# A step of group B computes the scores of both its chunks directly behind the first batch of transposes

**Trace summary.** How to read it: one execution, slowest core, us unless ns; L and a number is a source line. 1 busy time by engine, 2 the same in 40 slices (tenths; PEclk the granted TensorE clock), 3 DMA queues, 4 the chain that set the end, 5 groups by cost and what they waited for, 6 DMA issues and landing times.

```text
span 2000.0 us, 36519 instructions
## 1 busy us (share of the span) xinstructions
PE 1869.9 (93%) x13351; PEld 1561.7 (78%) x13351; DVE 979.8 (49%) x2519; ACT 626.0 (31%) x1359; POOL 680.4 (34%) x860
## 2 busy tenths in 40 slices
PE   5799999999999999999999998989999899999992
PEld 2467887679999999999999996656665688888772
DVE  2244513467777788873000004887777133342726
ACT  1122233421111111111111116988887322122120
POOL 1122211012222222222222224866666543444741
PEclk8899999979999999999999999999999999999996
DMA  7874433113222222222222244431220233346463
GB/s 226 261 250 135 124 98 111 32 38 94 85 89 85 85 86 90 85 85 85 85 85 85 85 120 115 106 84 46 58 52 19 88 121 121 122 124 182 117 216 90
DMA packets 209716, 213.27 MB, mean 107 GB/s; under 512 B 23152, under 2 KB 167280, under 8 KB 208768
## 3 DMA queue, kind: packets, MB, share of 16 engines
q1 hardware_dynamic: 178320, 172.38, 30.4%
q10 hardware_dynamic: 29952, 35.08, 5.0%
q0 software_dynamic: 1328, 4.26, 0.7%
HBM read 181.31 MB, written 34.55 MB: 108 GB/s over the span
## 4 chain that ended last, share of the span: by engine, by line
issue 45%; PE 25%; POOL 18%; ACT 5%; DVE 4%; DMA 3%; POOLq 1%; SPq 0%; ACTq 0%; DVEq 0%
POOL w_lo L1088 8%; POOL w_lo L1137 8%; PE psum L1684 4%; PE psum L1641 3%; PE psum L1663 3%; DMA ada_ring<-in_w_ada_dram 2%; PE psum L1511 2%; PE psum L1469 2%; PE psum L1512 2%; PE psum L1513 2%; ACT p_rows L972 2%; PE psum L1550 2%; PE psum L1552 1%; PE psum L1551 1%; ACT over_z_evacuated L994 1%
## 5 line engine op out<-in xcount | busy, mean ns | idle before, releaser
L1550 PE MATMUL psum<-h_hi,w_hi 128*128 128x364 f32 (+1 forms) x1728 | 577.5, 334 | 6.9 <-POOL w_lo L1088 6.2
L1552 PE MATMUL psum<-h_lo,w_hi 128*128 128x364 f32 (+1 forms) x1728 | 567.7, 329 | 0.0
L1551 PE MATMUL psum<-h_hi,w_lo 128*128 128x364 f32 (+1 forms) x1728 | 566.0, 328 | 0.0
L1088 POOL TENSOR_TENSOR w_lo<-w_raw,w_hi 128x512 fp32r<-128x512 f32 x144 | 185.5, 1289 | 701.5 <-ACT w_hi L831 701.4
L1550 PEld LDWEIGHTS psum<-h_hi,w_hi 128*128 128x128 f32 x1728 | 325.9, 189 | 44.7 <-issue 36.8
L1551 PEld LDWEIGHTS psum<-h_hi,w_lo 128*128 128x128 f32 x1728 | 325.8, 189 | 0.0
L1552 PEld LDWEIGHTS psum<-h_lo,w_hi 128*128 128x128 f32 x1728 | 325.6, 188 | 0.0
L1137 POOL TENSOR_TENSOR w_lo<-w_raw,w_hi 128x512 fp32r<-128x512 f32 x128 | 181.5, 1419 | 209.0 <-ACT w_hi L1017 209.0
L831 ACT ACTIVATE w_hi<-w_raw 128x512 fp32r<-128x512 f32 x144 | 90.7, 630 | 478.2 <-PE psum L1552 454.2
L1253 DVE MAX8 top<-scores 128x8 f32<-128x384 f32 (+6 forms) x210 | 185.4, 883 | 80.1 <-DVE scores L1256 79.9
L1733 PE MATMUL psum<-w_hi,mixed_halves 128*128 128x512 f32 x512 | 202.2, 395 | 11.1 <-POOL w_lo L1137 11.1
(11 more groups left out here) (206 smaller groups left out, 2674.2 us busy)
## 6 DMA issues: line engine op xcount, KB each, us to landing
w_raw<-in_w_in_dram SPq DMA_DIRECT2D x144, 256.0 KB, 2.8
w_raw<-in_w_out_dram SPq DMA_DIRECT2D x256, 128.0 KB, 2.9
z_transposed<-z_evacuated ACTq DMA_DIRECT2D x32, 544.0 KB, 2.7
ada_ring<-in_w_ada_dram SPq DMA_DIRECT2D x64, 256.0 KB, 3.9
ada_ring<-in_w_ada_dram SPq DMA_DIRECT2D x32, 512.0 KB, 5.1
stage<-in_w_ada_dram SPq DMA_DIRECT2D x32, 512.0 KB, 4.0
over_z_evacuated<-z_transposed SPq DMA_DIRECT2D x32, 272.0 KB, 4.5
q_transposed<-z_transposed SPq DMA_DIRECT2D x16, 272.0 KB, 4.8
```

The source lines that it names most:

```text
L1088: pool.tensor_tensor(v(wlo), raw3[ch][:, :, 0:width], v(whi).bitcast(F32), ALU.subtract).then_inc(lo_ready.sem, 1)
L1550: pe.matmul(Z, w(whi), hh[:, kt_, a:b], start=(kt_ == 0), stop=False)
L1551: pe.matmul(Z, w(wlo), hh[:, kt_, a:b], start=False, stop=False)
L1552: ins = pe.matmul(Z, w(whi), hl[:, kt_, a:b], start=False, stop=(kt_ == KT - 1))
```

**Timings so far.**

| | before |
|---|---|
| median of 3 runs | 1999.81 us (1998.09 to 2002.83) |
| profiled execution: its time, its span | 2001.68 us, 2000.0 us |
| TensorE matmul busy | 1869.9 us (93%) |
| VectorE busy | 979.8 us (49%) |
| ScalarE busy | 626.0 us (31%) |
| GpSimd busy | 680.4 us (34%) |

**Reference program.**

```python
    bias = bias_tab[_t5_bucket(sel_pos - qpos[None, :, None])]
    bias = bias.reshape(B, T, topk, KV, G).transpose(0, 3, 4, 1, 2).astype(f32)
    s = jnp.einsum('btkgd,btskd->bkgts', q, kg).astype(f32) * HEAD_DIM ** -0.5 + bias
    s = jnp.where(valid[:, None, None], s, -jnp.inf)
    p = jax.nn.softmax(s, axis=-1).astype(v.dtype)
    out = jnp.einsum('bkgts,btskd->btkgd', p, vg)
```

**Patch.** In the loop over a step's slots `j`, the scores of chunk `j` were issued in slot `j`, so that the second chunk stood behind the first slot's `p_v` and the second batch of transposes, where there is one. Now all chunks of the step are issued in slot 0. `q_k`, `transposes` and `p_v`, and the programs of the other engines, are as before. Items of group A have one chunk, and their order does not change.

```diff
             for j in range(max(len(due), nc_)):
                 if j < len(due):
                     transposes(due[j])
-                if j < nc_:
-                    q_k(step, j)
+                if j == 0:
+                    for c in range(nc_):
+                        q_k(step, c)
                 if step < NA and not due:
```

**Predicted.** TensorE was taken to set group B's pace, with second chunks bound by banks VectorE frees; 13 us of waits less 4 saved less 2 of slack gave +7 us, so 2006.5 us, range 1998 to 2015.

**After the run.** Change in run time: +0.59%.

The changed kernel takes 2010.81 us (median of 8 runs, 2005.41 to 2016.95) against 1997.71 us for the kernel before in the same set (8 runs, 1995.09 to 2002.83). The ratio estimated from all these runs is 1.0059, 95% interval 1.0044 to 1.0075: slower by 0.6%, about 12 us. (The two medians alone differ by 13.1 us.)

The account below looks back on a forecast made before the run.

Parts of the forecast that it names:

- The first term: New TensorE waits for PSUM banks before second chunks of tiles 4 and 5 in group B: about 13 us for 8 pairs.
- The 1.7 us per pair: Per head pair, tile 4's wait of 1.4 us, with passed-over work behind it, and tile 5's of 0.6 us.
- The 2 us that later slack would take up: Part of the new wait on TensorE in group B that later slack absorbs: 2 us off the loss.
- The saving of 4 us: Second scores directly behind the first on TensorE save 0.1 us of changes of kind in 40 steps: 4 us.
- The strongest way to the other side: VectorE, fed earlier, runs ahead; new waits vanish, up to 0.15 us saved in 40 steps: 1994 us; chance of faster 0.13.

**Why the prediction was right, and its sum too small.**

The prediction was 2006.5 us, slower by 0.3%, in a range of 1998 to 2015; measured were 2010.81 us against 1997.71, ratio 1.0059 (1.0044 to 1.0075). Direction, mechanism and range held. The forecast sum was 13 us of new waits, less 4 us saved, less 2 us taken up by later slack, so +7 us; that is about half of the 12 to 13 measured.

**The main cause.** Group B slows down because the second chunk of a tile that follows another two-chunk tile (4 behind 7, 5 behind 8) is issued before VectorE has freed its PSUM banks, and TensorE stands still with other ready work behind it. In the trace TensorE's waits for VectorE's last pass grew from 3.6 to 13.1 us, and group B from 237.9 to 250.3 us. Moving the scores forward only in the steps that follow a two-chunk step kept the whole loss (ratio 1.0087); moving them only in the others took group B from 237.9 to 236.1 us (ratio 0.9982). Leaving out 0.76 us of VectorE's work ahead of the release cut the wait at tile 4 from 1.43 to 0.76 us.

**The waits were foreseen to a tenth.** The prediction took the start of tile 4's second chunk as bound by VectorE, whatever stands ahead of it, and expected a wait of about 1.4 instead of 0.38 us, and one of about 0.6 instead of 0 at tile 5. Measured were 1.43 and 0.54 us. It also held that VectorE would be no earlier at tile 7 although its scores were: in the trace the second chunk was ready at 1414.6 and taken up at 1415.82. And the work that was passed over did follow behind the wait: in pairs without a fall of the clock the step of tile 4, from its first scores to the next tile's, took 1.04 us more than before, and that of tile 5 0.63 us more.

The Trainium skill, "PSUM — Partial Sum Buffer", section "Engine vs sequencer instructions", says that matmuls start and complete in program order. The trace agrees: in the 1.43 us no product of probabilities and values ran. Those products did not need what VectorE was doing: in the kernel before, the same ones ran from 1415.21, while VectorE was on tile 7's scores until 1416.64.

```profile
1415.21 0.32 PE L1684 MATMUL psum<-p_transposed,indexer 128*64 128x128 f32 x1
```

**The first term, 13 us for eight pairs, was taken too wide.** The 1.7 us per pair are right (1.04 + 0.63 measured), but only in pairs 1 to 5 of 0 to 7, where the pipeline is full and the tiles stand in the common order. The last two pairs, in other orders, lost nothing together (-0.64 and +0.62 us), and the first, where the pipeline was still short of work, lost 0.66 without the fall of its clock. So the waits, after what these three pairs got back, are worth 5 x 1.67 + 0.66 = 9.0 us.

**The 2 us that later slack would take up came in those three pairs only.** In pairs 1 to 5, where TensorE had been busy 48 of 50 us, nothing was taken up: each kept the full 1.41 us to its end. In the others later waits shrank. Pair 6 had waited 1.27 and 1.54 us with products until VectorE freed their bank, and no longer did; in pair 0 a wait of 1.28 us for scores fell to 0.53. In all, the waits of products for that pass fell from 5.4 to 2.0 us.

**The saving of 4 us was too large.** It was to come from fewer changes between scores, transposes and products. Pairs 1 to 5 got back 0.26 us each outside the two steps that wait, and 0.28 us with the scores moved only in the steps that follow a one-chunk tile: about 1.3 us in the five, not 4 in all.

**These two errors nearly cancel, which is luck.** Waits less slack were forecast at 11 us and came to 9.0; the saving was forecast at 4 us and came to 1.3. Without the falls of the clock group B lost 9.0 - 1.3 = 7.7 us, close to the 7 forecast.

**The clock was left out.** In the profiled execution the granted clock fell from 2.4 to 1.2 GHz for 3.4 us behind three of the 1.4 to 1.5 us waits, at a cost of 1.5 to 1.65 us each, 4.7 us in all: pair 2 took 31.68 us where the pairs without a fall took 30.19. So the trace's 12.4 us are 9.0 of waits, less 1.3, plus 4.7. A second trace of the same kernel had one fall instead of three and 247.2 us in group B. Of the other executions only the mean granted clock of the span is on record: a median of 0.975 in the eight of the changed kernel, and of 0.981 in 23 of the kernel before, taken with the variants. That goes with more falls, but doesn't say where they lie: the traced execution of the kernel before had 0.973, with no fall in group B.

The falls come behind waits. In the eight traces (two of the changed kernel, one each of the kernel before and of five variants) eight falls begin in group B, each 0.1 to 1.3 us behind the end of a wait of TensorE of 1.4 to 1.6 us. Eighteen other waits of that length had none behind them in group B. The Trainium skill, "TensorE: Matmul & The Clock Gate", section "A second HAM failure mode: psum-queue depth-cycling", describes a TensorE that idles often between groups of matmuls while it cycles through PSUM banks, and whose clock swings between half and full for that. The falls here are between the same two levels, and six of the eight come behind waits for such banks.

That a wait causes the fall is likely but not shown. With four dummy products put into the wait at tile 4 the traced execution had no fall in the first seven pairs, but the kernel took 2009.62 us (ratio 1.0060), no less than without them, and its mean clock was no higher. The variant that moved the scores only in the steps that follow a one-chunk tile had a fall too, behind a wait of 1.54 us that the kernel before also has, there without a fall.

**The strongest way to the other side** in the forecast, that VectorE, fed earlier, would run ahead and the waits vanish, failed, since VectorE is itself held there: before tile 7 it waited 1.74 us for ScalarE in the kernel before, and fed earlier it waited just as long.

**What to carry to other kernels.**

Before work is moved forward in an in-order queue, look for what frees its buffer, and when: if that engine ends later than the new place, the work doesn't start earlier, and all that was passed over starts later by its own length. Price it by the release in the trace, step by step: here the 17 steps of 40 that follow a two-chunk step cost all, and the other 23 gained a little. Where the place of the instruction is free, put it as late as the release and fill the gap with work that is ready; where only some steps can take the move, make the move in those.

**What the runs showed of the hardware.**

TensorE's granted clock can fall to half for 3.4 us right behind a stretch in which the engine was busy two thirds of the time or more: 2.87 of 4.30 us ahead of the fall in pair 2, and 3.90 of 5.33 in the second trace's pair 5, each with a wait of 1.43 us at its end. The same wait came without a fall in other pairs, so two executions of one kernel differ in the number of falls (three and one here). A median over several runs is needed to see a change of half a per cent in such a kernel.
